# A decoder layer's q, k and v projection in three passes over the tiles with split operands

**Profile.** One profiled execution on the slowest core, in us unless ns is written; L12 is line 12 of the kernel. 1 busy time (PEld: TensorE's weight loads), 2 busy tenths in 40 slices (PEclk: granted clock), 3 DMA queues, 4 the chain that ended last, 5 costly groups with the idle time before them and its releaser, 6 DMA issues.

```text
span 4016.7 us, 45127 instructions
## 1 busy us (share of the span) xinstructions
PE 2992.6 (75%) x16414; PEld 1503.9 (37%) x16414; DVE 2592.7 (65%) x6569; ACT 549.2 (14%) x1648; POOL 1109.5 (28%) x1220
## 2 busy tenths in 40 slices
PE   6999999999897666666666666666666666666655
PEld 2548999988775222222222222222222222211111
DVE  3754434353366777777777777777777777777765
ACT  1223333341211000000000000000000000000000
POOL 2330000000001333333333333333333333333332
PEclk8999999999998888888888888888888888888877
DMA  6112222226576999999999999999999999999998
GB/s 218 60 48 92 81 70 71 75 91 214 210 255 236 413 416 416 410 412 415 414 411 419 412 411 418 406 410 417 417 405 418 416 411 411 416 411 411 415 417 348
DMA packets 229078, 1286.78 MB, mean 320 GB/s; under 512 B 29236, under 2 KB 59172, under 8 KB 90694
## 3 DMA queue, kind: packets, MB, share of 16 engines
q0 software_dynamic: 152064, 1107.36, 67.2%
q1 hardware_dynamic: 76792, 176.54, 12.5%
HBM read 1240.33 MB, written 45.51 MB: 320 GB/s over the span
## 4 chain that ended last, share of the span: by engine, by line
DMA 33%; PE 22%; issue 7%; POOL 5%; DVE 4%; ACT 0%; SPq 0%; DVEq 0%; POOLq 0%
DMA rows<-in_uv,ids 33%; PE psT L2214 12%; PE psY L2200 8%; POOL rows L2150 5%; DVE rows L2255 1%; PE ps_query L1530 1%; DMA wide<-in_w_pq 1%; PE psY L1870 1%; PE ps_scores L1552 0%; DVE dots L2255 0%; PE ps_query L1538 0%; ACT qT_p L1567 0%; DVE pick L1658 0%; DVE pick L1655 0%; DVE picked L1661 0%
## 5 line engine op out<-in xcount | busy, mean ns | idle before, releaser
L2255 DVE CUSTOM_DVE_ANT_0 rows<-rows,psY 128x1024 f32<-128x1024 f32 x1056 | 1280.1, 1220 | 642.3 <-DMA rows<-in_uv,ids 335.1
L2150 POOL DMA_INDIRECT rows<-in_uv,ids x1056 | 994.8, 942 | 1741.1 <-PE psT L2214 1479.4
L2200 PE MATMUL psY<-h_now,ident 32*128 32x512 f32 x4224 | 735.4, 771 | 900.9 <-DVE dots L2255 895.0
L2214 PE MATMUL psT<-rows,coef_spread 128*32 128x512 f32 x4224 | 772.2, 870 | 1.4 <-DVE coef_spread L2274 1.4
L2200 PEld LDWEIGHTS psY<-h_now,ident 32*128 32x128 f32 x4224 | 187.0, 207 | 1225.9 <-DVE dots L2255 1156.2
L2214 PEld LDWEIGHTS psT<-rows,coef_spread 128*32 128x32 f32 x4224 | 144.1, 144 | 604.5 <-issue 493.9
L864 PE MATMUL conv_bank<-hi_part,w_hi 128*128 128x352 f32 x960 | 318.0, 331 | 10.2 <-DVE w_lo L857 10.2
L1530 PE MATMUL ps_query<-wide,h2T_now 128*128 128x256 f32 (+1 forms) x1152 | 318.5, 404 | 4.1 <-DMA wide<-in_w_pq 3.9
L864 PE MATMUL conv_bank<-hi_part,w_lo 128*128 128x352 f32 x960 | 309.2, 322 | 0.0
L864 PE MATMUL conv_bank<-h_lo,w_hi 128*128 128x352 f32 x960 | 309.1, 322 | 0.0
L1530 PEld LDWEIGHTS ps_query<-wide,h2T_now 128*128 128x128 f32 (+1 forms) x1152 | 199.8, 189 | 247.8 <-issue 220.0
(11 more groups left out here) (217 smaller groups left out, 3356.4 us busy)
## 6 DMA issues: line engine op xcount, KB each, us to landing
w_raw<-in_w_units SPq DMA_DIRECT2D x56, 512.0 KB, 4.0
rows<-in_uv,ids POOLq DMA_INDIRECT x1056, 11.1
w_ada_late<-in_w_ada SPq DMA_DIRECT2D x16, 1024.0 KB, 6.7
gates_d<-gate_tanh SPq DMA_DIRECT2D x16, 528.0 KB, 2.6
gate<-gates_d SPq DMA_DIRECT2D x16, 528.0 KB, 4.0
w_qkv<-in_w_qkv SPq DMA_DIRECT2D x3, 2048.0 KB, 15.3
h2T_d<-h2T SPq DMA_DIRECT2D x9, 512.0 KB, 3.6
merged_hi_d<-merged_hi SPq DMA_DIRECT2D x8, 528.0 KB, 5.1
```

The costliest lines, as they stand in the source:

```text
L2150: nc.gpsimd.indirect_dma_start(ring[r][:], None, d["uv"], bass.IndirectOffsetOnAxis(ap=top.idsT[t % 2][:, n:n + 1], axis=0)).then_inc(land ...
L2200: mm = nc.tensor.matmul(psB[g % 2][:, c * HALF:(c + 1) * HALF], bc(ident[at:at + NS, col:col + 1], [NS, P]), h2[t % 2][at:at + NS, c * HAL ...
L2214: mm = nc.tensor.matmul(acc[NS * i:NS * i + NS, c * HALF:(c + 1) * HALF], spread[q % 4][:, i, :], ring[(G * q + i) % R][:, D + c * HALF:D ...
L2255: nc.vector.tensor_tensor_reduce(ring[r][:, 0:D], ring[r][:, 0:D], psB[g % 2][:], 1.0, 0.0, ALU.mult, ALU.add, a[q % 2][:, i:i + 1]).then_ ...
```

**Old kernel.**

| what | before |
|---|---|
| median time | 4019.07 us |
| the profiled execution's own time | 4018.54 us |
| its span in the profile | 4016.7 us |
| TensorE busy | 2992.6 us |
| VectorE busy | 2592.7 us |
| ScalarE busy | 549.2 us |
| GpSimd busy | 1109.5 us |
| first projection product starts | 47.5 us |
| last ends, as its copy to SBUF starts | 292.8 us |
| first product of the next stage | 310.5 us |

**Reference program.**

```python
def trunk_layer(x, c, ...):
    mod = (jax.nn.silu(c) @ w_ada + b_ada)[:, None, :]
    sh1, sc1, gt1, sh2, sc2, gt2 = jnp.split(mod, 6, axis=-1)
    h = rms_norm(x, norm1) * (1 + sc1) + sh1
    # z = h @ w_in; parts: q (1024), k (256), v (256), then conv and gate columns
    q, k, v, u, b_gate, g_attn, g_conv = in_projection(h, w_in, q_norm, k_norm, pos)
    # q and k: rms_norm per head of 64, times q_norm or k_norm, then rope
    attn = sliding-window attention with sinks (sample rows: against a cache of 128)
    conv_y = causal_conv(...)
    merged = sigmoid(g_attn) * (attn @ w_attn_o) + sigmoid(g_conv) * ((b_gate * conv_y) @ w_conv_o)
    x = x + gt1 * (merged @ w_out)
    h2 = rms_norm(x, norm2) * (1 + sc2) + sh2
    return x + gt2 * peer(h2, w_peer_q, sub_keys, peer_u, peer_v), ...
```

**Change tried.** The projection takes the three column blocks one after the other, k and v first, and the tiles inside each: 27 items, of which the first three are the sample tile's. For the prompt tiles each product is three, of float32r parts. The rounded part of the turned tile is written by ScalarE straight from PSUM and the rest by VectorE, before and not after the projection; the turned float32 tile is kept for the sample rows alone. w is split as well, block by block: ScalarE rounds it, VectorE writes the rest over the w it came from. The rope tables are made on VectorE, once per item. The modulation stage loads the first two x tiles and the third block of w instead of the first, and stores the modulation rows once more, repeated per sample row, which two loads then read instead of sixteen. The sample attention starts at item 6 and takes a sequence every two items.

```diff
...
-            sp.dma_start(w_qkv[:, :, 0:512], d["w_qkv"][:, :, 0:512]).then_inc(d["w_qkv_loaded"][0], 16)
+            sp.dma_start(attnT[0:NS, 6, 0:SEQ], d["x"][SEQ:T, :]).then_inc(d["x_first_loaded"][0], 16)
+            sp.dma_start(attnT[:, 7, 0:SEQ], d["x"][0:P, :]).then_inc(d["x_first_loaded"][1], 16)
+            sp.dma_start(w_qkv[:, :, 1024:QKVW], d["w_qkv"][:, :, 1024:QKVW]).then_inc(d["w_qkv_loaded"][2], 16)
...
+            sp.dma_start(d["modrows_s"][:, 0:NM * 512].rearrange("(b t) n -> b t n", t=DEC_T),
+                         bc(mod[1:NR, :].unsqueeze(1), [DEC_B, DEC_T, NM * 512])).then_inc(mods_stored, 16)
+            sp.wait_ge(mods_stored, 48)
...
-    SLOTS_N = 12
-    COLS = slice(0, 512), slice(512, 1024), slice(1024, QKW)
-    HEADS = slice(0, 8), slice(8, NH), slice(NH, NQK)
+    ORDER = (2, 0, 1)
+    W_COLS = slice(0, 512), slice(512, 1024), slice(1024, QKVW)
+    ITEMS = 3 * NX
+    FIRST_PROMPT = 3
+    FIRST_SLOT, PERIOD = 24, 8
...
+        x, h = (page(0), page(7)), (page(1), page(5))
+        g1, sh1, squares = page(2), page(3), page(4)
+        x_s = page(6)
+        hT_s = attnT[:, :, SEQ:T]
+        w_hi_a = m.sb("w_qkv_hi_a", [P, DK, 512], F32R)
+        w_hi_last = m.sb("w_qkv_hi_last", [P, 2, 512], F32R)
+        pages_b = w_hi_pages + [w_hi_last]
+        cos, sin, cos_g, sin_g = ([m.sb(f"{n}{b}", [P, HD]) for b in range(2)] for n in ("cos", "sin", "cos_weighted", "sin_weighted"))
+        ss, rs = ([m.sb(f"{n}{b}", [P, 1]) for b in range(2)] for n in ("ss", "rs"))
+        qkv = m.sb("qkv", [P, 3, 512])
+        rot = [m.sb(f"rot{b}", [P, 512]) for b in range(2)]
+        qk = m.sb("qk_k_twice", [P, 2, 512])
+        g1_s = qk[:].rearrange("p a n -> p (a n)")
+        sh1_s = qkv[:].rearrange("p a n -> p (a n)")[:, 0:D]
...
+        def item(i):
+            if i < FIRST_PROMPT:
+                return 0, ORDER[i]
+            group, n = divmod(i - FIRST_PROMPT, NT)
+            return n + 1, ORDER[group]
...
+        def w_hi(k, c):
+            if ORDER.index(c) == 1:
+                return pages_b[k // 2][:, k % 2, :]
+            return w_hi_a[:, k, :]
...
         uses = [("h", 0)]
-        for n in range(NX + 1):
-            uses += [("h", n + 1)] if n + 1 < NX else []
-            uses += [("q", n - 1), ("k", n - 1)] if n >= 2 else []
+        for i in range(ITEMS + 2):
+            uses += [("heads", i - 2)] if is_prompt(i - 2) else []
+            uses += [("h", i + 1)] if i + 1 <= NT else []
         use_of = {what: at + 1 for at, what in enumerate(uses)}
...
+            for dst, col in ((g1_s, 1), (sh1_s, 0)):
+                sp.dma_start(dst[0:NS, :], d["modrows_s"][:, col * D:(col + 1) * D]).then_inc(mods_loaded[0], 16)
             for dst, col in ((g1, D), (sh1, 0)):
                 sp.dma_start(dst, d["modrows"][0:1, col:col + D].partition_broadcast(P).rearrange("p a n -> p (a n)")).then_inc(mods_loaded[1], 16)
-            load_x(1)
+            load_x(2)
+            load_tables(0)
+            for kind, at in enumerate((0, NH * HD)):
+                for table, turn in ((norm_w, 0), (norm_w_turned, HD // 2)):
+                    sp.dma_start(table[:, kind, :], d["gain"][at + turn:at + turn + HD].partition_broadcast(P)).then_inc(norm_w_loaded, 16)
+            load_w(0)
...
             def move_h(n):
-                rows = rows_of(n)
-                if n >= 2:
-                    act.wait_ge(qkv_mult, 3 * (n - 1))
-                    act.wait_ge(h_kept, n - 1)
-                move_T(hTc[n % 2][:, :, 0:rows], psT[:, :, 0:rows], use_of["h", n])
-
-            def move_qkv(n, c):
-                r = slice(0, rows_of(n))
-                act.wait_ge(qkv_mult, 3 * n + c + 1)
-                if n:
-                    act.wait_ge(qkv_read, 3 * (n - 1) + c + 1)
-                if c == 2 and n == 1:
-                    act.wait_ge(v_kept, 1)
-                if c == 2 and n >= 2:
-                    act.wait_ge(v_stored, 16 * (n - 1))
-                nc.scalar.activation(qkv[r, c * 512:(c + 1) * 512], psQ[(3 * n + c) % 2][r, :], ACT.Copy).then_inc(qkv_moved, 1)
-
-            def square_qk(n, c):
-                r = slice(0, rows_of(n))
-                act.wait_ge(qkv_moved, 3 * n + c + 1)
-                if n:
-                    act.wait_ge(roped, 3 * (n - 1) + c + 1)
-                nc.scalar.activation(sq[r, COLS[c]], qkv[r, COLS[c]], ACT.Square).then_inc(qk_squared, 1)
-
-            def move_q(n):
-                if n >= 2:
-                    act.wait_ge(q_stored, 16 * (n - 1))
-                move_T(qT[:], psT[:, :, :], use_of["q", n])
-
-            def move_k(n):
-                if n >= 2:
-                    act.wait_ge(k_stored, 16 * (n - 1))
-                move_T(kT[:], psT[:, 0:NKV, :], use_of["k", n])
+                rows, cols = rows_of(n), dram_rows(n)
+                act.wait_ge(psT_full, use_of["h", n])
+                if n == 0:
+                    nc.scalar.activation(hT_s, psT[:, :, 0:rows], ACT.Copy).then_inc(h_moved, 1)
+                nc.scalar.activation(h_hi[:, :, cols], psT[:, :, 0:rows], ACT.Copy).then_inc(hi_made, 1)
+
+            def round_w(c):
+                act.wait_ge(qkv_loaded[c], 16)
+                turn = ORDER.index(c)
+                if turn == 1:
+                    act.wait_ge(psT_full, use_of["h", NT])
+                    act.wait_ge(x_squared, NX)
+                if turn == 2:
+                    act.wait_ge(qkv_mult, FIRST_PROMPT + NT)
+                for k in range(DK):
+                    nc.scalar.activation(w_hi(k, c), w_qkv[:, k, W_COLS[c]], ACT.Copy).then_inc(w_hi_made, 1)
...
+            def rest_of_w(c):
+                turn = ORDER.index(c)
+                dve.wait_ge(qkv_mult, turn + 1)
+                for k in range(DK):
+                    dve.wait_ge(w_hi_made, DK * turn + k + 1)
+                    nc.vector.tensor_tensor(w_lo[:, k, W_COLS[c]], w_qkv[:, k, W_COLS[c]], w_hi(k, c).bitcast(F32), ALU.subtract).then_inc(w_lo_made, 1)
...
+            def rest_of_h(n):
+                cols, rows = dram_rows(n), rows_of(n)
+                dve.wait_ge(hi_made, n + 1)
+                nc.vector.tensor_tensor(h_lo[:, :, cols], psT[:, :, 0:rows], h_hi[:, :, cols].bitcast(F32), ALU.subtract).then_inc(psT_free, 1)
+
+            def tables(i):
+                r, b, kind = slice(0, rows_at(i)), i % 2, int(is_k(i))
+                if i == 0:
+                    dve.wait_ge(norm_w_loaded, 64)
+                if i >= 2:
+                    dve.wait_ge(roped, i - 1)
+                dve.wait_ge(rope_loaded[b], 32 * (i // 2 + 1))
+                nc.vector.tensor_tensor(cos_g[b][r, :], norm_w[r, kind, :], cos[b][r, :], ALU.mult).then_inc(tables_ready, 1)
+                nc.vector.tensor_tensor(sin_g[b][r, :], norm_w_turned[r, kind, :], sin[b][r, :], ALU.mult).then_inc(tables_ready, 1)
...
+            rest_of_h(0)
+            for i in range(ITEMS + 2):
+                for q in range(4):
+                    slot = 4 * i + q
+                    if q == 0 and 1 <= i <= ITEMS:
+                        sum_squares(i - 1)
+                        tables(i - 1)
+                    if q == 1 and 1 <= i <= NT:
+                        rest_of_h(i)
+                    if q == 2 and 1 <= i <= ITEMS:
+                        norm_and_rope(i - 1)
+                    if q == 1 and i == 1:
+                        rest_of_w(ORDER[0])
+                    if q == 3 and i == NT:
+                        rest_of_w(ORDER[1])
+                    if q == 1 and i == FIRST_PROMPT + NT + 1:
+                        rest_of_w(ORDER[2])
+                    if q == 3 and i + 2 <= NT:
+                        make_h(i + 2)
...
+            def project(i, q):
+                n, c = item(i)
+                rows, cols = rows_of(n), dram_rows(n)
+                if q == 0:
                     if n == 0:
                         pe.wait_ge(qkv_loaded[c], 16)
-                    pe.wait_ge(psT_free, use_of["h", n])
-                    if use >= 2:
-                        pe.wait_ge(qkv_moved, use - 1)
-                for k in (at, at + 1):
-                    mm = nc.tensor.matmul(psQ[use % 2][0:rows, :], hTc[n % 2][:, k, 0:rows], w_qkv[:, k, c * 512:(c + 1) * 512],
-                                          start=(k == 0), stop=(k == DK - 1))
-                if at + 2 == DK:
+                        pe.wait_ge(h_moved, 1)
+                    else:
+                        pe.wait_ge(psT_free, use_of["h", n])
+                    if i >= 2:
+                        pe.wait_ge(qkv_moved, i - 1)
+                for k in (2 * q, 2 * q + 1):
+                    first, last = k == 0, k == DK - 1
+                    if n == 0:
+                        mm = nc.tensor.matmul(psQ[i % 2][0:rows, :], hT_s[:, k, :], w_qkv[:, k, W_COLS[c]], start=first, stop=last)
+                        continue
+                    if n == 1:
```

(199 more changed lines are left out.)

275 lines of the change are left out of this document (100 added, 175 removed).

**Outcome.** The edit saved 0.51% of the run time.

The kernel now takes 3998.95 us (median of five runs, 3995.83 to 4002.4) against 4019.07 us before; the ratio is 0.9949, with a 95% interval of 0.9938 to 0.996. That is 20 us less, where 30 were forecast; it lies in the range given.

A forecast was written before the change was run, and what follows sets the result against it. TensorE was taken to bound the kernel between about 74 and 293 us. The terms -35 (products) + 8 (waits) - 4 (head) + 1 (tail) sum to -30 us, giving 3989 us, range 3976 to 4003.

The forecast's parts named there:

- That term: Prompt projection on TensorE: 192 products go from 165 us to 130 us with three split products each, 35 us less.
- The charge of 8 us for waits: In-order waits of about a microsecond, mostly in the first pass and where the weights are split, add 8 us.
- 1 more for the tail: Tail of the projection: a 512-wide last item instead of a 256-wide one makes it 1 us longer.
- The work added to VectorE: Rest of h 10 us, rest of w 16, tables some 8; VectorE's 148 us of some 220 become about 180 of 185.
- "a few" back: In the projection, GpSimd losing its long operations gives VectorE a few us back.
- The rival, that VectorE becomes the bound: VectorE with its head-norm waits takes 230 us for the stretch instead of 219, kernel about 4030 us; slower given 0.03.
- The head: Before the projection, 16 small loads issued over 5 us become two, 4 us less.

**Why the direction was right, the stretch better than forecast and the head worse.**

**The main cause.** The change is faster, 3998.95 against 4019.07 us, because TensorE sets the pace of the projection of the prompt tiles, and three products of 512 columns in float32r, the rounded float32 type of the split parts, take 0.70 us where one float32 product takes 0.858 us. With the change whole but for one float32 product in place of the three (the two small terms left out), the kernel took 4030.67 us, 31.7 us more, and the stretch from the first prompt product to the last copy 218.9 instead of 188.5 us. TensorE's granted clock is at the same level, 2.4 GHz (0.98 to 0.99 of it), for the stretch on both sides. 192 x (0.858 - 3 x 0.2325) is 30.8 us, and the experiment gives 30.4 us. The forecast had 35 us: it took a split product of 512 columns for some 0.225 us from the 352-column ones, and it is 0.2325 us, so that 576 of them make 134 us and not 130. That term was 4 us too large.

**The charge of 8 us for waits failed.** The forecast charged 8 us for TensorE waiting on VectorE's in-order work. From the first prompt product to the next stage's first, the time fell from 239.7 to 206.1 us, 33.6 us; the forecast's terms for this part (35 less for products, 8 more for waits, 1 more for the tail) make 26 less. TensorE stood idle for 3.4 us between the first prompt product and the last copy before, and for 3.5 us after: the added work cost it no wait. The products give 31 us of the 33.6. Two turns of x tiles, about 1 us each, stand in this stretch before and ahead of it after, and give 2 more.

**The work added to VectorE was mis-sized.** The forecast put VectorE's work in this stretch at 148 us before and about 180 after (rest of h, rest of w, tables). It is busy for 147.7 us before and 143.0 after. The new work is there, some 29 us in the stretch (6 of the 8 rests of h at 1.215 us, 16 of the 24 rests of w at 0.68 us, 48 table operations at 0.2 us), but the forecast counted only "a few" back, and two operations alone give back some 22. In the kernel before they read, for their main shape, over the time up to the projection's end (line, engine, operation, tiles, shape, count | busy us, mean ns | idle before):

```profile
L624 DVE TENSOR_TENSOR sq<-qkv,rsh 128x512 f32<-128x512 f32 x16 | 18.0, 1128 | 24.3 <-POOL rsh L562 24.3
...
L635 DVE TENSOR_TENSOR rot<-sq,sin_gained 128x256 f32<-128x256 f32 x16 | 18.5, 1156 | 1.2
```

The same two operations in the kernel after:

```profile
L686 DVE TENSOR_TENSOR qkv<-qkv,rsh 128x512 f32<-128x512 f32 x16 | 11.0, 686 | 16.2 <-POOL rsh L624 16.2
...
L691 DVE TENSOR_TENSOR rot<-qkv,sin_weighted 128x256 f32<-128x256 f32 x16 | 6.8, 425 | 1.7
```

The multiplication by the head norms has a mean of 1128 ns before and 686 after, the one by the sin table 1156 and 425: 19 us less in these two shapes. What changed beside them is that GpSimd no longer splits the turned tile, in operations of 1.08 and 2.74 us. The trace of before separates the two kinds within one kernel. Here is one pair beside GpSimd's split, and the same two lines 11 us later, without it:

```profile
147.70 1.03 POOL L551 CAST hi_part<-wide 128x1024 fp32r<-128x1024 f32 x1
147.78 1.50 DVE L624 TENSOR_TENSOR sq<-qkv,rsh 128x512 f32<-128x512 f32 x1 [0.28 <-POOL rsh L562]
148.81 2.68 POOL L553 TENSOR_TENSOR h_lo<-wide,hi_part 128x1024 fp32r<-128x1024 f32 x1
149.38 2.39 DVE L635 TENSOR_TENSOR rot<-sq,sin_gained 128x256 f32<-128x256 f32 x1
...
158.51 0.69 DVE L624 TENSOR_TENSOR sq<-qkv,rsh 128x512 f32<-128x512 f32 x1 [2.04 <-POOL rsh L562]
...
160.85 0.41 DVE L635 TENSOR_TENSOR rot<-sq,sin_gained 128x256 f32<-128x256 f32 x1
```

Of the 27 multiplications by the sin table before, 7 ran beside GpSimd's subtraction (line 553); they took 2383 to 2389 ns, and each ended 0.28 us behind it. The other 20 ran beside no work of GpSimd and took 426 ns at most, as after the change (428). The Trainium skill (GPSIMD Engine Reference, Specifications) says that GpSimd's SBUF interfaces are shared with VectorE and that instructions of VectorE with two SBUF inputs contend for them; both lines have two, and the trace agrees with it. No run changed GpSimd's work alone.

**The rival, that VectorE becomes the bound, fell.** It gave about 4030 us. With 14 us of VectorE's work left out (the cos multiplication) the kernel took 3995.98 us, and the way from the first prompt product to the next stage was 1.8 us less. A bound engine would have given back nearly all of the 14 us.

**The head was wrong, by 15 us.** The step of the forecast was: fourteen small loads fewer, so everything behind them starts 4 us earlier. In fact the first prompt product starts 11.3 us later (82.1 against 70.8 us; the forecast took the sample tile before for done at about 74 us). The forecast left out what else the change does to the queue and to the order at the head:

- The second store of the modulation rows, from which the two loads read. It ends the modulation stage later: the next stage's first instructions of SyncE begin at 39.7 us and not 35.8 us. The sample rows are turned at 45.6 us against 46.0, so 0.4 us is left of the 4. With the sixteen loads put back and that store taken out, they were turned at 44.4 us and the kernel took 3997.66 us: the exchange was worth nothing that the times show.
- The load of the fourth x tile. The changed stage makes its tiles two items ahead, so it needs that tile during the sample tile's products, but issues its load behind 4 MB of w, the mask, the cache rows and 2 MB of cache copies. ScalarE waited 15.5 us for it and TensorE 7.3 us behind that, the main part of the 11.3. TensorE then turned the tile in 1.94 us instead of 1.06 and ran seven products at half pace, 0.43 us apart; both together cost some 2 us. With that one load issued right behind w, the wait of TensorE was 0.8 us, the next stage began at 283.4 instead of 288.2 us, and the kernel took 3993.02 us: 26 us less than before.
- Work moved in front of the first prompt product: before the change TensorE turns one prompt tile ahead of it (at 55.9 us), after it three (56.1, 65.1 and 80.5 us). It also waits 0.9 us for the second block of w.

The half pace is TensorE's clock. In the rows of the changed kernel the granted clock (third column from the end) is 0.50 behind the 7.3 us of idle, the 1.2 GHz level of the two, and 1.00 from 85.2 us on:

```profile
80.50:82.00 1.50, 1.50 (x7) 1.50 (x8) 0.87 (x2) 0.00 (x0) 1.33 (x3) 0.50 0.63 121
82.00:85.20 3.20, 3.20 (x10) 2.55 (x9) 3.12 (x5) 2.17 (x3) 0.64 (x1) 0.50 0.29 118
85.20:88.00 2.80, 2.80 (x13) 2.27 (x12) 2.78 (x5) 0.00 (x0) 0.80 (x2) 1.00 0.01 3
```

In the run with the load moved, with 0.8 us of idle, it stayed at 1.00. The Trainium skill (TensorE: Matmul & The Clock Gate, "What's actually happening") says that the low clock is the default and that activity releases it; the trace agrees, in that the clock is low behind the idle time and back at 2.4 GHz after 4.7 us of work.

**How far the forecast was luck.** It had 30 us less and the kernel takes 20 less. The head came out 15 us worse than forecast, the part from the first prompt product to the next stage 8 us better, and some 2 to 3 us were lost in the later stages. The head's error alone would have put the kernel near 4004 us, just outside the range of 3976 to 4003; that the time fell inside is owed in part to two errors that cancel.

**The rest.** The tail did not grow by the 1 us forecast: from the last copy to the next stage's first product it is 17.6 us after and 17.7 before. Of the 22.3 us gained at that product, 20.1 are left at the first gather, 19.5 at the end of the trace. Most of that loss shows in the trace. The merge's first product is 22.8 us earlier than before (857.6 against 880.4 us), behind the same idle time of 6.81 us, but TensorE's clock stays low for 5.8 us behind it and not 2.9. Before:

```profile
880.43:883.28 2.85, 2.85 (x10) 2.85 (x11) 2.85 (x2) 2.85 (x3) 0.00 (x0) 0.50 1.02 425
```

The same place after:

```profile
857.63:863.46 5.83, 5.82 (x20) 5.83 (x21) 5.83 (x3) 5.83 (x4) 0.00 (x0) 0.50 0.95 381
```

That costs some 1.5 us. In the run with the fourth x tile's load moved, the low clock lasted 2.8 us there and the loss was absent at that place. About 1 us more goes between 1100 and 1150 us, and was not followed further.

**What to carry to other kernels.**

Where a stage is bound by TensorE and its operands are float32, three float32r products of split parts are worth it as soon as the parts can be made on engines with room: here 0.70 against 0.858 us each. Price the head of a reordered stage by its queue: a tile made one item further ahead needs its load that much further ahead too, before the large loads that are not needed yet. Two loads in place of sixteen gain nothing if a store that must land first is added for them. Before adding a product's work to an engine, see whether its present durations are its own (2389 ns beside GpSimd's subtraction against 425 for the same operation without it). And when a stretch is timed, find its true first record: a merged line of the timeline can hold the sample tile's last products and the prompt tile's first ones together.

**What the runs showed of the hardware that was not expected.**

- The issue of a small load (the mask, 8 KB) took 6.84 us of SyncE when it stood behind two loads of w of 2 MB, and the one of the moved x load 4.80 us in its place (the mask's, next behind it, 0.55 us); most other issues here take 0.3 to 0.5 us. So what stands behind such loads is issued late, beside arriving late.
- An idle gap on TensorE before the first prompt product can cost more than its own length, and how much varies: 7.3 us of idle were followed by a slow turn and seven products 0.43 us apart, 6.6 us (in the run without the cos multiplication) by a slow turn and four, 0.8 us by none. In the run with the sixteen loads, behind 3.8 us of idle, the turn and the first two products still went at full pace, and the seven products behind them were slow.
- A product of 512 columns in float32r keeps a pace of 0.2325 us at 2.4 GHz, more than half of the 0.427 us that it keeps at 1.2 GHz; one of 352 columns keeps 0.160 us.
